# The prompt's delta rule: state steps of one pair and preparation of another placed in the gaps between a pair's inverse products

**Trace summary.** The page is one execution under the profiler, slowest core; times in us unless marked ns, Lnnn a source line. Parts: engine busy times, 40 slices in busy tenths (PEclk is TensorE's granted clock), DMA queues, the critical chain, the costliest instruction groups (busy, mean ns, idle before and its releaser), DMA issues. The chain is left out here.

```text
span 3284.9 us, 41198 instructions
## 1 busy us (share of the span) xinstructions
PE 2616.2 (80%) x16047; PEld 2072.5 (63%) x16047; DVE 1348.7 (41%) x2196; ACT 953.5 (29%) x1279; POOL 727.1 (22%) x546
## 2 busy tenths in 40 slices
PE   8896488869957778649844569999898996999970
PEld 8864345549935667649833458888645544777750
DVE  1131355545437443520177511111132204888858
ACT  1100165542231111120244121111000114777740
POOL 2230044342211111242244121111000151110004
PEclk9898589989976787779956679999897898999985
DMA  4454500021100000021000121111213006999973
GB/s 125 110 166 71 135 1 1 1 80 45 34 26 34 1 1 1 4 87 48 21 1 1 55 106 48 38 48 38 80 32 138 0 0 265 398 393 401 395 295 141
DMA packets 82477, 317.51 MB, mean 97 GB/s; under 512 B 14414, under 2 KB 32478, under 8 KB 61654
## 3 DMA queue, kind: packets, MB, share of 16 engines
q1 hardware_dynamic: 56198, 255.78, 21.9%
q10 hardware_dynamic: 17552, 34.47, 3.4%
q0 software_dynamic: 8608, 25.65, 2.2%
HBM read 281.50 MB, written 38.55 MB: 97 GB/s over the span
## 5 line engine op out<-in xcount | busy, mean ns | idle before, releaser
L2284 DVE TENSOR_TENSOR ex_low<-ex_raw,ex_high 128x2048 fp32r<-128x2048 f32 x138 | 308.3, 2284 | 140.3 <-ACT ex_high L2280 139.6
L2280 ACT ACTIVATE ex_high<-ex_raw 128x2048 fp32r<-128x2048 f32 x138 | 256.3, 1910 | 25.9 <-ACT o L2474 15.4
L171 PE MATMUL ps<-mg_high,mg_wg 128*128 128x344 f32 x576 | 191.0, 332 | 41.4 <-POOL mg_wg L1854 41.4
L1007 POOL TENSOR_SCALAR np_z<-np_z,np_sm 128x640 f32<-128x640 f32 (+12 forms) x128 | 128.3, 1018 | 324.6 <-DVE np_sm L978 324.6
L173 PE MATMUL ps<-mg_low,mg_wg 128*128 128x344 f32 x576 | 184.4, 320 | 0.0
L172 PE MATMUL ps<-mg_high,mg_wg 128*128 128x344 f32 x576 | 184.4, 320 | 0.0
L1872 PE MATMUL ps<-o,mg_wb 128*128 128x344 f32 x576 | 170.4, 452 | 0.0
L171 PE MATMUL ps<-hx_high,hgp_w 128*128 128x344 f32 x384 | 123.7, 322 | 42.0 <-DVE hx_low L163 42.0
L2295 PE MATMUL ps<-ex_high,ex_xh 128*128 128x512 f32 x368 | 150.2, 408 | 8.4 <-DVE ex_xl L2518 8.4
L2296 PE MATMUL ps<-ex_high,ex_xl 128*128 128x512 f32 x368 | 147.1, 400 | 0.0
L2297 PE MATMUL ps<-ex_low,ex_xh 128*128 128x512 f32 x368 | 146.9, 399 | 0.0
(11 more groups left out here) (516 smaller groups left out, 6264.0 us busy)
## 6 DMA issues: line engine op xcount, KB each, us to landing
ex_raw<-in_w_eg SPq DMA_DIRECT2D x46, 1024.0 KB, 7.1
ex_raw<-in_w_eu SPq DMA_DIRECT2D x46, 1024.0 KB, 9.5
ex_raw<-in_w_ed SPq DMA_DIRECT2D x46, 1024.0 KB, 9.6
mg_raw<-in_w_mg SPq DMA_DIRECT2D x24, 512.0 KB, 3.6
scratch_s_rows<-o ACTq DMA_DIRECT2D x23, 512.0 KB, 8.9
dnp_w<-in_w_dn SPq DMA_DIRECT2D x16, 512.0 KB, 3.6
hgp_w<-in_w_hg SPq DMA_DIRECT2D x16, 512.0 KB, 3.5
ns_pg<-in_cache ACTq DMA_DIRECT2D x32, 192.0 KB, 2.8
```

The source lines that it names most:

```text
L171: pe.matmul(out, w[:, 0, k, :], x.high[:, k, tokens], start=first, stop=False)
L1007: o = pool.tensor_scalar(zz, zz, sm[:, n % SLOTS, x:x + 1], None, ALU.mult)
L2280: act.activation(self.high[:, q], self.raw[:, q], ACT.Copy).then_inc(self.high_done[q], 1)
L2284: eng.tensor_tensor(self.low[:, q], self.raw[:, q], self.high[:, q], ALU.subtract).then_inc(self.low_done[q], 1)
```

**Old kernel.**

| what | value |
|---|---|
| time, median of three | 3290.88 us (3287.18 to 3291.82) |
| profiled execution, its own time | 3286.61 us |
| its span in the profile | 3284.9 us |
| mean granted clock of TensorE | 0.863 |
| busy: PE, DVE, ACT, POOL | 80%, 41%, 29%, 22% |

**Task.**

```python
def _gated_delta(q, k, v, beta, g, s0):
    '''S_t = exp(g_t)(I - beta_t k_t k_t^T) S_{t-1} + beta_t k_t v_t^T, o_t = S_t^T q_t (chunked, exact).'''
    ...
    def step(S, xs):
        qc, kc, vc, bc, gc = xs
        G = jnp.cumsum(gc, -1)
        dec = jnp.where(incl, jnp.exp(jnp.where(incl, G[..., :, None] - G[..., None, :], 0.0)), 0.0)
        kb = kc * bc[..., None]
        A = jnp.where(strict, jnp.einsum('bhtk,bhsk->bhts', kb, kc) * dec, 0.0)
        Tm = lax.linalg.triangular_solve(eye + A, jnp.broadcast_to(eye, A.shape), left_side=True, lower=True)
        u = Tm @ (vc * bc[..., None])
        w = Tm @ (kb * jnp.exp(G)[..., None])
        v_new = u - w @ S
        attn = jnp.einsum('bhtk,bhsk->bhts', qc, kc) * dec
        o = (qc * jnp.exp(G)[..., None]) @ S + attn @ v_new
        S = S * jnp.exp(G[..., -1])[..., None, None] + jnp.einsum(
            'bhtk,bhtv->bhkv', kc * jnp.exp(G[..., -1:] - G)[..., None], v_new)
        return S, o
```

**Change tried.** The work of a chunk is cut into pieces: four of preparation (`first`, `second`, `third`, `turn`) and three of a state step (`keys`, `new`, `out`). Each of a pair's six levels has two gaps, one after the products `Wm` and one after the two products with it. A table, `GAPS`, puts into the twelve gaps the state steps of the pair before and the preparation of the pair after; every engine's queue follows the same table. The preparation of the first pair stands ahead of the loop, one lane after the other, and the state steps of the last pair behind it. Tiles that live from one pair to the next are doubled (`[P, 2, 2, C]`), `A`, `Wm` and `atm` no longer share space, and the PSUM banks are 2 per lane for the levels, 2 for the state step and 2 for preparation. The strict mask on `A` is left out, since the masks of the levels cover it; `rhs` and `S` are updated by one operation per head from PSUM in place of three and two whole ones; GpSimd multiplies v by beta. Removed lines that are printed above are left out of the diff.

```diff
@@ -1227,21 +1227,20 @@
...
-        lo = sb("lo", [P, 3, P])
-
-        egb, kt, vt, AT, A, at, X, Y, qks, dec, qg, kd = (sb(n, [P, 2, C]) for n in (
-            "egb", "kt", "vt", "AT", "A", "at", "X", "Y", "qks", "dec", "qg", "kd"))
-        Wm = A
-        atm = (qks, dec)
+        lo = sb("lo", [P, 2, P])
+        dec, A, Wm, atm0, atm1 = (sb(n, [P, 2, C]) for n in ("dec", "A", "Wm", "atm0", "atm1"))
+        X, Y, AT, at, qg, kd, bv = (sb(n, [P, 2, 2, C]) for n in ("X", "Y", "AT", "at", "qg", "kd", "bv"))
+        atm = (atm0, atm1)
         vn, rhs = sb("vn", [P, C]), sb("rhs", [P, C])
         dcol = sb("dcol", [P, 2, 2, H4])
+        last_eg = sb("last_eg", [P, 2, 2, H4])
+        beg = sb("beg", [P, NBLK, H4])
         block = ctx.enter_context(nc.Block())
         hd = lambda h: slice(h * P, (h + 1) * P)
         as4 = lambda t: t.rearrange("p (h x) -> p h x", h=H4)
@@ -1249,172 +1248,266 @@
         NP = NBLK // 2
         lanes = range(2)
         chunk = lambda i: slice(i * BLK, (i + 1) * BLK)
+        KS, VN, ONE, TWO = 4, 5, 6, 7
+        GAPS = [[("keys", -1, 0)],
+                [("new", -1, 0)],
+                [("out", -1, 0)],
+                [("keys", -1, 1), ("first", 1, 0)],
+                [("new", -1, 1), ("second", 1, 0)],
+                [("out", -1, 1), ("third", 1, 0)],
+                [("turn", 1, 0)],
+                [("first", 1, 1)],
+                [("second", 1, 1)],
+                [("third", 1, 1)],
+                [("turn", 1, 1)],
+                []]
+        PREPARE = ("first", "second", "third", "turn")
+        STEP = ("keys", "new", "out")
+
+        def gap(p, g):
+
+            return [(what, 2 * (p + d) + L) for what, d, L in GAPS[g] if 0 <= p + d < NP]
...
-            sp.dma_start(lo[:], dr["lo"]).then_inc(s["in"], 16)
+            sp.dma_start(lo[:], dr["lo"][:, 0:3:2, :]).then_inc(s["in"], 16)
...
         @block.tensor
+            def piece(what, i):
+                t, e, L = chunk(i), (i // 2) % 2, i % 2
+                if what == "first":
+                    if i:
+                        pe.wait_ge(s["ATc"], i)
+                    for h in range(H4):
+                        mm = pe.matmul(ps[:, ONE, hd(h)], sel[32:36, h, :], small[32:36, t], start=True, stop=True)
+                    mm.then_inc(s["g"], 1)
+                    if i:
+                        pe.wait_ge(s["atc"], i)
+                    for h in range(H4):
+                        mm = pe.transpose(ps[:, TWO, hd(h)], z[:, 4 + h, t], c.ident[:])
+                    mm.then_inc(s["kT"], 1)
+                if what == "second":
+                    pe.wait_ge(s["diff"], i + 1)
+                    for h in range(H4):
+                        mm = pe.matmul(ps[:, ONE, hd(h)], z[:, 4 + h, t], z[:, 4 + h, t], start=True, stop=True)
+                    mm.then_inc(s["kk"], 1)
+                    pe.wait_ge(s["kTc"], i + 1)
+                    for h in range(H4):
+                        mm = pe.transpose(ps[:, TWO, hd(h)], z[:, 8 + h, t], c.ident[:])
+                    mm.then_inc(s["vT"], 1)
+                if what == "third":
+                    pe.wait_ge(s["vTc"], i + 1)
+                    for h in range(H4):
+                        mm = pe.matmul(ps[:, TWO, hd(h)], z[:, h, t], z[:, 4 + h, t], start=True, stop=True)
+                    mm.then_inc(s["qk"], 1)
+                if what == "turn":
+                    pe.wait_ge(s["A"], i + 1)
+                    for h in range(H4):
+                        mm = pe.transpose(ps[:, ONE, hd(h)], A[:, L, hd(h)], c.ident[:])
+                    mm.then_inc(s["turnedA"], 1)
+                    pe.wait_ge(s["qks"], i + 1)
+                    for h in range(H4):
+                        mm = pe.transpose(ps[:, TWO, hd(h)], dec[:, L, hd(h)], c.ident[:])
+                    mm.then_inc(s["turnedQ"], 1)
+                if what == "keys":
+                    if i:
+                        pe.wait_ge(s["Su"], i)
+                        pe.wait_ge(s["oc"], i)
+                    else:
+                        pe.wait_ge(s["S0"], 1)
+                    for h in range(H4):
+                        mm = pe.matmul(ps[:, KS, hd(h)], z[:, 4 + h, t], S[:, hd(h)], start=True, stop=True)
+                    mm.then_inc(s["ks"], 1)
+                if what == "new":
+                    pe.wait_ge(s[f"XYs{L}"], (i // 2 + 1) * R)
+                    pe.wait_ge(s["rhs"], i + 1)
+                    for h in range(H4):
+                        mm = pe.matmul(ps[:, VN, hd(h)], Y[:, e, L, hd(h)], rhs[:, hd(h)], start=True, stop=True)
+                    mm.then_inc(s["vn"], 1)
+                    pe.wait_ge(s["qg"], i + 1)
+                    for h in range(H4):
+                        pe.matmul(ps[:, KS, hd(h)], S[:, hd(h)], qg[:, e, L, hd(h)], start=(h == 0), stop=False)
+                if what == "out":
+                    pe.wait_ge(s["vnc"], i + 1)
+                    pe.wait_ge(s["kd"], i + 1)
+                    for h in range(H4):
+                        mm = pe.matmul(ps[:, VN, hd(h)], kd[:, e, L, hd(h)], vn[:, hd(h)], start=True, stop=True)
+                    mm.then_inc(s["U"], 1)
+                    pe.wait_ge(s["atc"], i + 1)
+                    for h in range(H4):
+                        mm = pe.matmul(ps[:, KS, hd(h)], vn[:, hd(h)], at[:, e, L, hd(h)], start=False, stop=(h == H4 - 1))
+                    mm.then_inc(s["ou"], 1)
+
+            pe.wait_ge(s["in"], 32)
+            for i in lanes:
+                for what in PREPARE:
+                    piece(what, i)
             for p in range(NP):
...
+                e = p % 2
                 for l in range(1, LEV):
                     n = p * R + l
                     for L in lanes:
                         pe.wait_ge(s[f"X0{L}"], p + 1)
                         pe.wait_ge(s[f"atm{L}"], n)
+                        if n > 1:
                             pe.wait_ge(s[f"XYs{L}"], n - 1)
                         for h in range(H4):
+                            mm = pe.matmul(ps[:, 2 * L, hd(h)], atm[l % 2][:, L, hd(h)], X[:, e, L, hd(h)], start=True, stop=True)
                         mm.then_inc(s[f"Wm{L}"], 1)
+                    for what, i in gap(p, 2 * l - 2):
+                        piece(what, i)
                     for L in lanes:
                         pe.wait_ge(s[f"Wc{L}"], n)
                         for h in range(H4):
                             if l < LEV - 1:
+                                pe.matmul(ps[:, 2 * L, hd(h)], Y[:, e, L, hd(h)], Wm[:, L, hd(h)], start=True, stop=True)
+                            mm = pe.matmul(ps[:, 2 * L + 1, hd(h)], Wm[:, L, hd(h)], Y[:, e, L, hd(h)], start=True, stop=True)
                         mm.then_inc(s[f"XY{L}"], 1)
+                    for what, i in gap(p, 2 * l - 1):
+                        piece(what, i)
+            for i in (NBLK - 2, NBLK - 1):
+                for what in STEP:
+                    piece(what, i)
...
         @block.scalar
+            def piece(what, i):
+                e, L = (i // 2) % 2, i % 2
+                if what == "first":
+                    act.wait_ge(s["g"], i + 1)
+                    if i >= 4:
+                        act.wait_ge(s["ou"], i - 3)
+                        act.wait_ge(s["Su"], i - 3)
+                    act.activation(qg[:, e, L], ps[:, ONE, :], ACT.Exp)
+                    act.activation(last_eg[:, e, L], ps[:, ONE, P - 1:C:P], ACT.Exp).then_inc(s["egb"], 1)
+                    act.wait_ge(s["kT"], i + 1)
+                    act.activation(kd[:, e, L], ps[:, TWO, :], ACT.Copy).then_inc(s["kTc"], 1)
+                    act.wait_ge(s["diff"], i + 1)
+                    act.activation(dec[:, L], dec[:, L], ACT.Exp, scale=-1.0).then_inc(s["dec"], 1)
+                    act.activation(dcol[:, L, 1], dcol[:, L, 0], ACT.Exp).then_inc(s["dcx"], 1)
+                if what == "second":
+                    act.wait_ge(s["vT"], i + 1)
+                    act.activation(bv[:, e, L], ps[:, TWO, :], ACT.Copy).then_inc(s["vTc"], 1)
+                if what == "turn":
+                    act.wait_ge(s["turnedA"], i + 1)
+                    act.activation(AT[:, e, L], ps[:, ONE, :], ACT.Copy).then_inc(s["ATc"], 1)
+                    act.wait_ge(s["turnedQ"], i + 1)
+                    act.activation(at[:, e, L], ps[:, TWO, :], ACT.Copy).then_inc(s["atc"], 1)
+                if what == "new":
+                    act.wait_ge(s["vn"], i + 1)
+                    act.activation(vn[:], ps[:, VN, :], ACT.Copy).then_inc(s["vnc"], 1)
+                if what == "out":
+                    act.wait_ge(s["ou"], i + 1)
+                    act.activation(o[:, :, chunk(i)], as4(ps[:, KS, :]), ACT.Copy).then_inc(s["oc"], 1)
+
+            for i in lanes:
+                for what in PREPARE:
+                    piece(what, i)
             for p in range(NP):
...
                 for l in range(1, LEV):
                     for L in lanes:
```

(127 more changed lines are left out.)

4 lines of the change are left out of this document (removed).

**Effect.** The kernel now needs 3.8% less time.

The kernel takes 3163.39 us (3155.86 to 3165.31) against 3289.03 us (3285.05 to 3291.82) timed beside it: ratio 0.9615 (95% interval 0.9595 to 0.9634), 125.6 us less. The profiled span went from 3284.9 to 3160.3 us, 124.6 us less, and all of that lies in the stage that was changed. From the clearing of `S` to the end of the last state update the trace shows 366.3 us before (1022.78 to 1389.08, and not about 1040 to 1410 as said above) and 241.1 us after (1018.37 to 1259.43).

The account below looks back on a forecast made before the run. The prediction held that a serial chain across engines, no single engine, bounds the prompt's delta rule: 4 x 93 = 372 us before, 50 + 4 x (45 + 14) = 286 after, 86 less, so 3204 us, between 3160 and 3245.

Parts of the forecast that it names:

- The gaps: Prompt's delta rule: 46 us per pair of preparation and state steps go into gaps of the neighbouring pairs' levels.
- masks and smaller operations: Masks and smaller operations on S and rhs in the delta rule: said to save little besides, no size given.
- Fill and drain: Start and end of the delta rule stage: about 50 us remain, the fill taking one lane after the other.
- The levels: The inverse in each pair: about 47 us before, 7.3 us for the second level; 45 us per pair in the sum.
- the return: Pieces in the queues between the levels' operations: 14 us come back for each of four pairs, 56 in all.
- The clock of 0.90: TensorE's mean clock in the levels before the change: 0.90, against 0.71 in the steps and next preparation.
- The sum: Delta rule stage: 4 x 93 = 372 us before, 50 + 4 x (45 + 14) = 286 after, 86 less.
- What stands between the levels: In-order queues: VectorE's 20-odd us of pieces per pair stand between the levels' subtractions; perhaps half hides.
- The other side: Each of twelve gaps per pair stalls the levels by its piece's full latency: about 3306 us, slower given 0.03.

**Why the prediction was right, and where it was not.**

The prediction said 86 us less, about 3204 us with a range of 3160 to 3245, by one cause: preparation and state steps leave the serial chain and go into the gaps between the products of the levels. The change brought 125.6 us (3289.0 to 3163.4), by two causes. With the gaps emptied and everything else of the change kept, the kernel took 3230.0 us: the new pieces in serial order were worth 58.8 us, and filling the gaps with them another 66.6. The direction and the mechanism of the gaps were right; that the time still fell into the range, 3.4 us above its lower end, was luck, since every term of the sum was too long and one cause had no term.

- **The gaps** were to take 46 us of preparation and state steps of each pair off the serial chain, and they do: a middle pair takes 53.6 us with filled gaps and 75.0 without. The 66.6 us are what the gaps add to the new pieces. The new order shortens the very chain that the gaps then hide, so the two shares depend on which comes first; the old pieces placed in the gaps were not run.
- **The step that was wrong** is the sentence that masks and smaller operations save little besides: the new pieces also have another order inside, and the prediction had no term for it. Two runs put one part of that order each into the kernel before, with its masks and operations kept. With the state update waiting for its own products instead of the whole output, and the products of S and qg issued ahead of the copy of v_new, the kernel took 36.8 us less; with the four products of the decay ahead of the eight others, and their own semaphore, 24.6 us less. Each gain is known to about 10 us. Added up they would explain the 58.8, but both together were not run. The smaller operations seem to play a small part: the two state steps of the third pair take 23.1 us before, 16.3 with the earlier state update alone and 14.1 with all the new pieces in serial order. No run isolates them.
- **Fill and drain**, the first pair's preparation and the last pair's state steps, which no gap hides, were put at 50 us and are 40.4: 23.25 us of first preparation, 13.6 us of last state steps (1245.85 to 1259.43), and 3.6 us ahead of the first product. Those 3.6 us hold a new wait: TensorE's first product now stands behind the load of the masks, which before overlapped the first products. The two last state steps take 7 us each, where before a step took 11 to 12 (24.2 us for the two of the third pair, 1272.56 to 1296.76); this is where the new pieces enter the forecast's sum most plainly, with about 10 us.

```profile
1021.93 2.07 PE L1284 MATMUL ps<-small,dn_sel 4*128 4x128 f32 x8 [4.86 <-DMA dp_lo<-in_lo]
```

- **The levels** were put at 45 us for a pair, and the return, by which the pieces in the gaps lengthen them, at 14 us. In the kernel before the levels took 41.6 us (1142.72 to 1184.37, where VectorE's state step begins): the 7.3 us that the prediction took for a level was read from the second one, where the clock was still rising; the next three took 6.2, and the last, with one product fewer, 5.5. The clock of 0.90 that it gave for the levels came from a stretch that holds 18 us of state steps; over the levels alone it is 0.90 too. After the change the four pairs average 50.2 us (1045.18 to 1245.85 is 200.7), a return of 8.5. Middle pairs return 11.9, so the 14 was nearly right for a pair with all its pieces; but the first pair has no state steps and the last no preparation in its gaps, and both were charged in full. The last pair, with state steps alone in its gaps, takes 41.4 us (1204.46 to 1245.85). Five levels of 6.2 us and a last one of 4.5, up to TensorE's first product of the state step, would be 35.3, so its state steps give back about 6 us, an estimate; the pair before it, with both, took 54.2 (1150.27 to 1204.46). So about two thirds of a full pair's return belong to the preparation.
- **The sum** then closes: 286 us forecast for the stage, 241.1 measured; of the 45 us between them 13.4 come from shorter levels, 21.9 from the smaller return and 9.6 from fill and drain. The 372 for the stage before was 366.3.
- **What stands between the levels**: the prediction held VectorE's pieces to be what comes back, and this is half of it. Doubling the products and transposes of the gaps, 42 us of TensorE, made the kernel 38.9 us longer; repeating three VectorE operations of each prepared chunk, 5.1 us per middle pair, made these pairs 4.6 us longer and the kernel 14.4. So neither engine had room for more work in a middle pair. TensorE works 94% of it; VectorE, busy 71%, shows where its preparation pieces stand ahead of a subtraction that TensorE waits for, 3.3 us at the entry of a pair.
- **The clock** is no cause of the size of the gaps by itself. The granted clock over a pair rose from 0.79 to between 0.97 and 1.00, its levels being 1.2 and 2.4 GHz. The serial order with TensorE's idle time filled by useless products reached 0.98 and took 3218.8 us, 11 us less than without them and 55 us more than the change; the intervals of those two serial runs overlap, so the 11 us rests on the traces, 306.1 and 295.2 us for the stage. In the 58.8 us of the new order the clock has a share that no run separates: over the stage it rose from 0.76 to 0.88 with the gaps still empty. The Trainium skill (TensorE: Matmul & The Clock Gate, section Loop structure matters more than you think) says that the loop nest decides whether matmuls keep the higher clock; this stage agrees, with 0.79 and 0.97 for nearly the same instructions.
- **The other side** was that each gap stalls the levels by the full latency of its piece, 3306 us. The levels of a middle pair take 7.9 to 11.2 us instead of the 6.2 of a later level before, with eleven of twelve gaps filled, so a gap costs about 1 to 2.5 us and not the 4 that it would have needed.

**What to carry to other kernels.**

When a diff moves work to another place, read its pieces for the order inside them and for what each wait waits for: here a state update that waited for the whole output, and an exponential that waited for twelve products instead of four, cost 36.8 and 24.6 us, together about as much as the interleaving gained if they add. Emptying the gaps and keeping the rest is the run that separates the pieces from their place; the old pieces in the new place would be the other half of that test. For the length of a repeated stage take one from the middle of the repeats, not the first ones, where TensorE's clock is still rising.

**What the runs showed of the hardware.**

VectorE operations with two SBUF operands can last much longer beside GpSimd. The kd product, which reads two SBUF tensors, is 0.68 us in the first preparation, while GpSimd is idle, and 1.76 us beside GpSimd's masks, while the subtractions of a PSUM operand stay at 678 to 685 ns on average:

```profile
1035.14 0.68 DVE L1476 TENSOR_TENSOR dp_kd<-dp_kd,dp_dcol 128x512 f32<-128x512 f32 x1
...
1044.99 7.95 POOL L1438 TENSOR_TENSOR dp_atm<-dp_AT,dp_up 128x512 f32<-128x512 f32 x5 [1.23 <-ACT dp_AT L1395]
...
1048.82 1.76 DVE L1476 TENSOR_TENSOR dp_kd<-dp_kd,dp_dcol 128x512 f32<-128x512 f32 x1
```

The Trainium skill (SBUF — State Buffer, section SBUF: two separate sides) says that a VectorE operation with two SBUF inputs and a GpSimd operation that reads SBUF exclude each other for a whole instruction; the two lengths agree with that.

A preparation of 23.25 us in which TensorE is busy 86% ran wholly at the lower of its two clocks (0.50), right behind a wait of 4.9 us for a load, while pairs with the same pieces between their levels ran at 0.97 and above. A matmul of 128 x 128 by 128 in fp32 stands in the trace as two instructions, 0.22 us at the full clock; a transpose as one, 0.11.
